# Other slot weights when feed-forward matmuls are laid between the mixers' steps, and an earlier place for the sample masks

**Profile.** How to read it: one execution, slowest core, us unless ns; L and a number is a source line. 1 busy time by engine, 2 the same in 40 slices (tenths; PEclk the granted TensorE clock), 3 DMA queues, 4 the chain that set the end, 5 groups by cost and what they waited for, 6 DMA issues and landing times.

```text
span 1709.0 us, 29158 instructions; the slowest of 8 cores (1698.0 to 1709.0 us)
## 1 busy us (share of the span) xinstructions
PE 1555.6 (91%) x9762; PEld 797.7 (47%) x9762; DVE 859.4 (50%) x1858; ACT 685.0 (40%) x1268; POOL 164.3 (10%) x184
## 2 busy tenths in 40 slices
PE   4768999988987999999999998999999899999996
PEld 2334454544444544444445553455444445444453
DVE  2743536652655355755355353563544654365325
ACT  3235344353433444336352353434362253435233
POOL 1210111110111011111001010010100100000000
PEclk9888999999999999999999998999999999999998
DMA  9999799896879789997999358424932454524332
GB/s 170 234 180 174 213 163 198 180 212 205 180 134 154 174 251 204 231 158 197 229 215 170 102 176 244 171 101 147 267 137 100 128 189 138 185 100 149 124 123 87
DMA packets 104113, 294.48 MB, mean 172 GB/s; under 512 B 17154, under 2 KB 67842, under 8 KB 80130
## 3 DMA queue, kind: packets, MB, share of 16 engines
q1 hardware_dynamic: 48546, 236.20, 42.3%
q0 software_dynamic: 54720, 56.14, 27.1%
q10 hardware_dynamic: 704, 0.29, 0.1%
HBM read 311.28 MB, written 68.62 MB: 222 GB/s over the span
## 4 chain that ended last, share of the span: by engine, by line
PE 68%; DMA 13%; DVE 9%; issue 6%; ACT 2%; POOL 1%; SPq 0%; DVEq 0%; ACTq 0%; POOLq 0%
PE pst L833 37%; PE pst L1124 24%; DMA s_fr<-wc 5%; DVE s_acc L1382 3%; DMA s_fr<-w_in 2%; PE pst L1056 2%; DMA x<-s_acc 2%; DMA s_mr<-wc 2%; DMA wc<-s_fr 1%; DMA wc<-s_mr 1%; PE pst L1105 1%; DVE s_acc L1385 1%; DVE s_hbuf L1698 1%; DMA yp<-s_acc 0%; PE pst L893 0%
## 5 line engine op out<-in xcount | busy, mean ns | idle before, releaser
L1124 PE MATMUL pst<-s_fr,s_hbuf 128*128 128x512 bf16 x2176 | 508.1, 384 | 15.6 <-DMA s_fr<-wc 14.5
L833 PE MATMUL pst<-s_xbF,s_fr 128*128 128x512 bf16 (+1 forms) x2560 | 511.6, 352 | 8.7 <-ACT s_sring L1341 4.9
L833 PEld LDWEIGHTS pst<-s_xbF,s_fr 128*128 128x128 bf16 x2560 | 230.3, 99 | 247.7 <-issue 24.5
L1341 ACT ACTIVATE s_sring<-pst 128x512 f32<-128x512 f32 x320 | 169.8, 533 | 426.0 <-PE pst L833 355.6
L1124 PEld LDWEIGHTS pst<-s_fr,s_hbuf 128*128 128x128 bf16 x2176 | 209.8, 99 | 254.9 <-issue 33.1
L833 PE MATMUL pst<-s_xbM,s_mr 128*128 128x512 bf16 (+1 forms) x1200 | 236.0, 345 | 6.5 <-ACT scr L1188 2.7
L1705 DVE SCALAR_TENSOR_TENSOR s_acc<-s_acc,pst 128x512 f32<-128x512 f32 x204 | 138.6, 685 | 190.8 <-PE pst L1124 190.6
L833 PEld LDWEIGHTS pst<-s_xbM,s_mr 128*128 128x128 bf16 x1200 | 107.0, 98 | 118.1 <-issue 10.6
L1698 DVE TENSOR_TENSOR s_hbuf<-s_sring 128x512 bf16<-128x512 f32 x120 | 73.3, 611 | 168.1 <-ACT s_sring L1341 168.0
L1344 ACT ACTIVATE s_hbuf<-s_sring 128x512 bf16<-128x512 f32 x200 | 113.1, 566 | 18.7 <-ACT s_sring L1341 0.4
L833 PE MATMUL pst<-s_mr,s_ymix 128*128 128x512 bf16 x480 | 112.2, 379 | 0.3 <-ACT scr L1188 0.3
(11 more groups left out here) (177 smaller groups left out, 1256.1 us busy)
## 6 DMA issues: line engine op xcount, KB each, us to landing
s_fr<-wc SPq DMA_DIRECT2D x118, 1024.0 KB, 7.1
s_mr<-wc SPq DMA_DIRECT2D x41, 1024.0 KB, 10.4
wc<-w_ff POOLq DMA_DIRECT2D x22, 1024.0 KB, 30.0
wc<-s_fr SPq DMA_DIRECT2D x15, 1024.0 KB, 11.5
s_fr<-w_ff POOLq DMA_DIRECT2D x10, 1024.0 KB, 14.0
x<-s_acc SPq DMA_DIRECT2D x17, 512.0 KB, 6.5
s_acc<-x SPq DMA_DIRECT2D x17, 512.0 KB, 7.9
s_acc<-xp SPq DMA_DIRECT2D x16, 512.0 KB, 11.0
```

The costliest lines, as they stand in the source:

```text
L833: ins = pe.e.matmul(out, lhsT, rhs, start=start and i == 0, stop=stop and i == len(pieces) - 1, **kw)
L1124: ins = pe.e.matmul(b.c(0, 512), hidden(k, q, hc, c * 128, 128), w.c(hc * 512, 512), start=hc == 0, stop=hc == 7)
L1341: act.e.activation(r.c(0, tn), bank("up", k, q, hc, t).c(0, tn), AF.Relu).then_inc(*free("up", k, q, hc, t))
```

**Timings so far.**

| what | value |
|---|---|
| median of 3 runs | 1856.05 us (1704.01 to 1915.11) |
| the profiled execution's own time | 1710.59 us |
| its span on the slowest core | 1709.0 us; all cores 1698.0 to 1709.0 us |
| TensorE busy | 1555.6 us, 91% of the span |
| VectorE busy | 859.4 us, 50% |
| ScalarE busy | 685.0 us, 40% |
| mean granted TensorE clock of the slowest core | 0.969 |

**Reference program.**

```python
def decoder_layer(x, hist_a, s0, hist_c, p):
    mix, ... = token_mixers(x, hist_a, s0, hist_c, ...)   # A conv3, B gated linear attention, C conv31, D gMLP
    x = layer_norm(ALPHA * x + mix, ln1_g, ln1_b)
    h = jnp.square(jax.nn.relu(x @ w_ff1)) @ w_ff2        # 1024 -> 4096 -> 1024
    return layer_norm(ALPHA * x + h, ln2_g, ln2_b), ...
# mixer B, for the samples (8 tokens each) with a carried state s0 of 4 heads x 32 x 64:
#   o = (intra-chunk attention + (q * exp(b)) @ S) , normalised per head, times b_norm_g * silu(z_g)
```

**Change tried.** Three weights of `room_of` change. The masked sample steps `sd` and `sg` get 3.0 for 2.0; a projection of the mixers gets 0.7 of its matmul time for all of it; the small steps `sc`, `ds`, `go`, `gt` and `ktr` get 1.4 for 0.7. `cout` gets none for 2.0. `weave` itself is as it was, so the same stages are laid in another relative order. In a block with samples the two first `sgm` stand ahead of `sp`, `gnb` and `gt` for 1 in the common list, and `sp`, `gnb`, `gt` follow in another order. The clearing of the query copies waits for the sum of squares (`gss`) of pair 1 in place of the read of its output bank.

```diff
     if stage[0] == "pause":
         return 4.0
-    if stage[0] in ("sd", "sg", "cout"):
-        return 2.0
+    if stage[0] in ("sd", "sg"):
+        return 3.0
     if stage[0] == "turn":
         return 3.5
+    if stage[0] in ("ah", "q", "k", "ac", "ab", "cg", "ca", "du", "g"):
+        return 0.7 * us_of(stage)
+    if stage[0] in ("sc", "ds", "go", "gt", "ktr"):
+        return 1.4
     return max(us_of(stage), 0.7) if us_of(stage) else 0.0
...
     if s:
-        out += [("sp", k, 0), ("sp", k, 1), ("sp", k, 2), ("cload", k), ("sc", k, 4), ("gnb", k, 1), ("gt", k, 1), ("sgm", k, 0), ("sgm", k, 1)]
+        out += [("sgm", k, 0), ("sgm", k, 1), ("sp", k, 0), ("gnb", k, 1), ("sp", k, 1), ("gt", k, 1), ("sp", k, 2), ("cload", k), ("sc", k, 4)]
         for r in range(4):
             out += [("sg", k, r)] + ([("sgm", k, r + 2)] if r < 2 else [])
...
                     if r < 2:
-                        dve.wait_ge(*read("go", k, 1))
+                        dve.wait_ge(*got("go", k, 1))
+                        dve.wait_ge(*at("gss", k, 1))
                         dve.e.memset(x.c(0, 512), 0.0).then_inc(*up("qzero", k, r))
```

**Outcome.** Slower: a run takes 0.67% more time than it did.

The change gained nothing and cost a little. The changed kernel took 1714.26 us, the median of 6 runs (1712.59 to 1795.93), and its ratio to the kernel before was 1.0067, with a 95% interval from 1.0039 to 1.0096. The times of the kernel before taken with it have a median of 1862.41 us (1702.14 to 1915.11). That median holds runs in which some of the cores had a lower granted clock, and the ratio leaves such runs of both kernels out. The ratio first rested on few runs of the kernel before. It was therefore measured twice more: 1.0043 (0.9991 to 1.0095) and 1.0026 (1.0003 to 1.0049).

A forecast was written before the change was run, and what follows sets the result against it. TensorE was taken to bound the kernel, with about 153 us of waiting. About 14 us gained on small waits against 4 us of costs made 10 us less than the profiled 1710.6 us: 1700 us, range 1680 to 1865 us.

The forecast's parts named there:

- TensorE bounds the kernel and no matmul is removed: Whole kernel: TensorE's matmuls fill 1555.6 of 1709.0 us; the change can only shorten waits, about 153 us in all.
- The masks, formed earlier, end the 6.7 us wait of the masked products nearly whole: Masked sample products: eight masks of 1.22 us each, issued just ahead; formed earlier they should end the 6.7 us nearly whole.
- Half of the other 16.0 us of small waits is saved: Waits of gated-output transposes (6.4 us), next output bank (5.1) and sample state products (4.5): half of 16.0 us gained.
- The four waits that the prediction counted on: Small chained steps: masked products, transposes, next output bank, state products, together 22.7 us, of which about 14 us gained.
- Projections with less feed-forward between them, and late weights, cost 4 us: Projections' evictions share ScalarE and VectorE with the feed-forward's; shifted order may lengthen the 14.5 us late-weight wait; 4 us for both.
- The fourfold late-weight wait that was feared: Second feed-forward product: bunched weight tiles on busy DMA, 14.5 us grows fourfold, some 1745 us; slower by over 2%: 0.05.

**Why the prediction was wrong.**

The prediction was 10 us less than the profiled 1710.6 us, so about 0.6% faster. The kernel came out 0.3% to 0.7% slower in three timings (ratios 1.0067, 1.0043 and 1.0026, the second with 1 in its interval); averaged over the cores it took 7.8 and 5.7 us more than the kernel before on two chips. The time of 1714.26 us lies in the range given, 1680 to 1865 us, but that range was so wide for the scatter of the kernel's own times that it says little; the sign was missed.

The main cause is this. The change acts on two kinds of stretches, with opposite results. Where the mixers woven into the feed-forward have no samples, the new weights shortened the feed-forward of blocks 2 to 4 from 588.0 to 585.5 us (both kernels on one chip). Where mixers with samples are woven in, the new weights and the new order lengthened it, from 235.5 to 239.2 us in block 1 and from 186.3 to 192.2 us in block 5. Made in the sample blocks alone, the change gave a ratio of 1.0072 (1.0046 to 1.0099), 11.4 us more on average over the cores; made only in the others it gave 0.9987 (0.9970 to 1.0004), 3.1 us less. The loss outweighs the gain. What was lost is time in which TensorE waits: in the feed-forward of block 5 its waits grew from 9.8 to 14.5 us (mean of the cores), above all for the scaling on VectorE that the transposes of the gated output need (2.8 to 6.1 us) and for weights from DMA (3.2 to 6.2 us), while others shrank.

Point by point:

- *TensorE bounds the kernel and no matmul is removed.* This held for the whole span, and it was read into stretches where it doesn't hold. In the second sample block of the changed kernel, between 1345.15 and 1351.5 us, VectorE's instructions stand back to back while TensorE waits 6.13 us. There VectorE sets the pace, and the order of the stages chooses which step waits.
- *The masks, formed earlier, end the 6.7 us wait of the masked products nearly whole.* This step failed. The wait fell to 5.2 us. It vanished in the first sample block and stayed in the second, where the waits are for the third and fourth masks (1.91 and 3.30 us), which the change did not move. And the price was left out of the sum: the two first masks take 3.9 us of VectorE's queue (1345.62 to 1349.48 us), in front of the scaling that the transposes wait for.
- *Half of the other 16.0 us of small waits is saved.* This step failed too. Those 16.0 us included 6.4 us for the transposes. Averaged over the cores of three traces each that wait went from 5.2 to 17.1 us, 11.9 us more, while the state products gained 2.9 us and the sample attention, not in the sum, 4.0 us. The four waits that the prediction counted on (masked products, transposes, next output bank, state products) had 23.0 us before and 28.8 us after (the same means): 5.8 us more in place of 14 us less. With the weights alone changed the transposes waited 11.4 us, and with the order alone 16.2 us, so both parts of the change draw them to where their operand isn't ready.
- *Projections with less feed-forward between them, and late weights, cost 4 us.* Near in size over the whole span, but not where it was looked for. The projections' waits for output banks that ScalarE (the gate's) and VectorE (the queries') have to empty grew by 3.9 us (4.8 to 8.7 us, mean of the cores of three traces each). The waits for weights that come too late fell in the feed-forward of blocks 2 to 4, on one chip from 13.3 to 10.9 us, which is nearly the whole gain there; they were 5.3 and 4.7 us in that of block 1; and they grew in that of block 5 from 3.2 to 6.2 us, which is half of its loss. With the new order alone they were 3.3 us in block 5 and with the new weights alone 6.4 us, so it is the new weights that bring them. The fourfold late-weight wait that was feared did not come. A smaller part is the clock: within the feed-forward of block 5 TensorE did 8.5 us of work at 1.2 GHz against 5.9 us before. Eight matmuls took 3.62 us at that level and 1.90 us at the full one, so about half of the 2.6 us is extra: some 1.3 us of the 5.9 us lost. The waits are the 4.7 us beside it.
- *Was it the scaling behind the masks alone?* No. With that one VectorE instruction put ahead of the masks the transposes waited 8.7 us in place of 17.1 us, yet the kernel took 1705.3 us on average over the cores against 1704.8 us without that step, and the ratio was 1.0023 (0.9982 to 1.0063). Waits for the gating's addition, 5.9 us together, had taken its place.

What stays open: how the loss in the sample blocks divides between weights and order. Over the whole kernel, averaged over the cores on one chip, the weights alone cost 7.6 us, the order alone 4.9 us and both together 7.8 us, so the two don't add up. In block 1 the order, added to the new weights, took time off (240.9 to 237.7 us); in block 5 it added some (189.8 to 190.9 us). Which of the several weights does it was not tried. The ratio of the changed kernel is also known only to be between about 1.000 and 1.010.

**What to carry to other kernels.**

Before moving steps of one engine closer to the steps that make their operands, look at the engine that makes the operands in that very stretch: where its queue is back to back, an earlier instruction is paid for by every later one, and here moving one instruction forward did not shorten the stretch. Price an instruction that is moved forward by what it is put in front of. And judge a schedule rule by stretches with common milestones, not by the whole time: here +0.7% and -0.1% were two parts of one result that looked like nothing. Compare such stretches only between executions on one chip.

**What was not expected of the hardware.**

A wait well under 6 us can already be followed by a lower clock. In the kernel whose scaling was put ahead of the masks, the eight feed-forward matmuls behind a wait of 2.01 us took 2.99 us, where eight shortly before it took 1.90 us; the granted clock had fallen to 1.2 GHz at 1350.78 us, just behind the wait. In the kernel before, the sixteen behind a wait of 3.63 us took 5.30 us; sixteen without one took 3.62 us (timeline of the kernel before):

```profile
1337.21 3.62 PE L1124 MATMUL pst<-s_fr,s_hbuf 128*128 128x512 bf16 x16
...
1394.84 0.60 PE L993 MATMUL pst<-scr 128*128 128x256 bf16 x4 [3.63 <-DVE scr L1543]
1395.27 5.30 PE L833 MATMUL pst<-s_xbF,s_fr 128*128 128x512 bf16 x16
```

So a wait of 3.63 us cost about 5.3 us (3.63 + 5.30 - 3.62). The same kernel's cores also differ among themselves: in its profiled execution before, the spans run from 1698.0 to 1709.0 us, about as wide as the largest effect measured here (11.4 us), so the mean of the cores showed what the slowest core's time could not. Chips, or the sessions on them, differ too: the same kernel before took 1697.0 us on one and 1703.7 and 1703.8 us on two others (mean of the cores, 17 to 22 executions each), as much as the whole change costs.
